# Narrower expert slots, two norms from one set of squares, and two modulation chunks moved into the mixers

**Profiler page.** One profiled execution on the slowest core, in us unless ns is written; L12 is line 12 of the kernel. 1 busy time (PEld: TensorE's weight loads), 2 busy tenths in 40 slices (PEclk: granted clock), 3 DMA queues, 4 the chain that ended last, 5 costly groups with the idle time before them and its releaser, 6 DMA issues. The chain is left out here.

```text
span 1745.4 us, 18889 instructions
## 1 busy us (share of the span) xinstructions
PE 1653.6 (95%) x7420; PEld 1132.2 (65%) x7420; DVE 758.8 (43%) x1458; ACT 428.6 (25%) x690; POOL 20.4 (1%) x23
## 2 busy tenths in 40 slices
PE   3999899999989998999999899999998999899997
PEld 3767743333367676333334688788886778788886
DVE  7766533233147674332331366576632541333301
ACT  4234211111042332111110462322202223322211
POOL 0100000000001000000000000000000000000000
PEclk9999899999999998999999999999999999999999
DMA  9647469999951673799999238577673223233340
GB/s 407 251 187 322 190 250 409 420 422 420 422 196 64 243 311 145 309 407 420 422 420 424 109 142 341 235 296 311 266 308 145 97 97 145 97 145 145 105 160 24
DMA packets 54527, 446.30 MB, mean 256 GB/s; under 512 B 6304, under 2 KB 6304, under 8 KB 6944
## 3 DMA queue, kind: packets, MB, share of 16 engines
q1 hardware_dynamic: 54432, 445.00, 63.3%
HBM read 443.93 MB, written 1.05 MB: 255 GB/s over the span
## 5 line engine op out<-in xcount | busy, mean ns | idle before, releaser
L442 PE MATMUL bank<-normed,weight_ring 128*128 128x256 f32 x1728 | 380.7, 384 | 18.4 <-ACT normed L1856 18.4
L442 PEld LDWEIGHTS bank<-normed,weight_ring 128*128 128x128 f32 x1728 | 332.5, 193 | 66.5 <-DVE normed L1208 20.3
L1245 DVE SCALAR_TENSOR_TENSOR weight_ring<-weight_ring,parameter_table 128x1024 f32<-128x1024 f32 x192 | 237.1, 1279 | 26.7 <-DMA weight_ring<-weights 26.7
L812 PE MATMUL bank<-weight_ring,arena 128*64 128x512 f32 x1024 | 244.3, 601 | 1.7 <-DVE arena L1216 1.7
L1216 DVE COPY arena<-bank 128x512 f32<-128x512 f32 (+3 forms) x136 | 78.8, 580 | 328.9 <-PE bank L735 102.2
L1856 ACT ACTIVATE arena<-bank,parameter_table 128x256 f32<-128x256 f32 (+1 forms) x182 | 101.5, 557 | 414.7 <-PE bank L442 211.3
L1208 DVE SCALAR_TENSOR_TENSOR arena<-bank,parameter_table,arena 128x255 f32<-128x255 f32 (+2 forms) x236 | 113.7, 482 | 185.5 <-ACT arena L1856 179.0
L1860 ACT ACTIVATE arena<-bank 128x512 f32<-128x512 f32 x120 | 71.6, 597 | 435.0 <-PE bank L735 136.1
L514 PE MATMUL bank<-normed,weight_ring 128*128 128x256 f32 (+1 forms) x672 | 154.2, 384 | 0.0
L1165 PE MATMUL bank<-arena,weight_ring 128*128 128x256 f32 x704 | 154.2, 379 | 0.0
L812 PEld LDWEIGHTS bank<-weight_ring,arena 128*64 128x64 f32 x1024 | 65.7, 136 | 128.6 <-issue 128.5
(11 more groups left out here) (156 smaller groups left out, 1381.4 us busy)
## 6 DMA issues: line engine op xcount, KB each, us to landing
weight_ring<-weights SPq DMA_DIRECT2D x310, 1024.0 KB, 10.0
weight_ring<-weights SPq DMA_DIRECT2D x43, 2048.0 KB, 9.2
weight_ring<-weights SPq DMA_DIRECT2D x16, 1408.0 KB, 6.2
parameter_table<-table SPq DMA_DIRECT2D x1, 3679.0 KB, 33.5
residual<-x_t SPq DMA_DIRECT2D x1, 1024.0 KB, 14.1
y_t<-residual SPq DMA_DIRECT2D x4, 256.0 KB, 2.1
parameter_table<-table SPq DMA_DIRECT2D x1, 727.5 KB, 4.1
weight_ring<-weights SPq DMA_DIRECT2D x2, 32.0 KB, 25.5
```

What stands on the lines that cost most here:

```text
L442: ins = pe.matmul(bank[0:width, (m - m0) * T:(m - m0 + 1) * T], w[:, k, m * P:m * P + width], rhs[:, k, :], start=start, stop=(k == nk - 1 ...
L812: ins = pe.matmul(bank[64 * j:64 * j + 64, :], mo.gath[:, half, k, rows:rows + 64], wv[:, 2 * kk + j, :], start=(k == 0), stop=(k == KT - 1))
L1245: vec.scalar_tensor_tensor(out=w, in0=w, scalar=col("one"), in1=row, op0=ALU.mult, op1=ALU.mult, accum_out=mods[:, 4 * j + m:4 * j + m + 1 ...
```

**Starting point.**

| what | value |
|---|---|
| profiled execution, its span | 1747.18 us, 1745.4 us |
| TensorE busy, VectorE busy, ScalarE busy | 1653.6 us (95%), 758.8 us (43%), 428.6 us (25%) |
| transfers within 305 to 436 us (experts, layer 0) | DMA share 1.01, 421 GB/s |
| TensorE busy within 305 to 349 us | 44.00 us of 44.00 us |
| products with 256 columns, line 442 | 1728 in 380.7 us busy |
| modulation passes of VectorE, line 1245 | 192 in 237.1 us busy |

**Reference program.**

```python
for layer in range(2):                                     # first block
    sh_mix, sc_mix, g_mix, sh_ffn, sc_ffn, g_ffn = split(silu(c) @ w_ada[layer] + b_ada[layer], 6)
    x = x + g_mix * token_mixer(rmsnorm(x, norm_mix_g[layer]) * (1 + sc_mix) + sh_mix)
    x = x + g_ffn * hierarchical_moe(rmsnorm(x, norm_ffn_g[layer]) * (1 + sc_ffn) + sh_ffn)
x = rmsnorm(x, final_norm_g)
for i in range(2):                                         # second block: rglru, then gla
    sh_m, sc_m, gt_m, sh_f, sc_f, gt_f = split(silu(c_2) @ ada_w[i] + ada_b[i], 6)
    x = x + gt_m * rmsnorm(mixer_i(rmsnorm(x, g[i, 0]) * (1 + sc_m) + sh_m), g[i, 1])
    x = x + gt_f * rmsnorm(conv_ffn(rmsnorm(x, g[i, 2]) * (1 + sc_f) + sh_f), g[i, 3])
```

**Patch.** Each expert now has 48 slots, laid side by side in `gath`, so the gathering products have 192 columns a half instead of 256. Gate and up still load 64 columns an expert: the 48 slots and 16 that belong to the next one or, at the end, to a strip filled with zeros. Their results stay in steps of 64 rows. The flag is raised from 49 tokens on.

At the seam both norms come from the same squares: the second mean square is a product of the squares with weights (final_g^2 + eps) / 1024 and with eps^2 as its bias, and the second norm reads x before the final norm has scaled it; the final norm's scaling of x follows it.

Each mixer computes chunks 5 to 13, counted through to chunks 0 and 1 of the next layer; chunks 2 and 3 lie beside the pairs 4 and 8. Two half chunks lie between the residual steps at the mixer's end, and the order of the transfers follows.

```diff
-EXPERT_SLOTS = 64
+EXPERT_SLOTS, EXPERT_STEP = 48, 64
+HALF_SLOTS = 4 * EXPERT_SLOTS
+GATHERED = HALF_SLOTS + EXPERT_STEP - EXPERT_SLOTS
-MOE_ADA = (0, 4, 8, 12)
+MOE_ADA = (4, 8)
...
-        beside = {("in", l, "bc"): 4, ("in", l, "tok"): 5, ("in", l, "rg"): 6, ("in", l, "z1"): 7, ("out", l, 1): 8,
-                  ("gate_up", l, 0, 0): 9, ("gate_up", l, 0, 1): 10, ("gate_up", l, 0, 2): 11}
+        beside = {("in", l, "bc"): 4, ("in", l, "tok"): 5, ("in", l, "hg"): 6, ("in", l, "z0"): 7, ("out", l, 0): 8,
+                  ("out", l, 1): 9, ("gate_up", l, 0, 0): 10, ("gate_up", l, 0, 1): 11, ("gate_up", l, 0, 2): 12,
+                  ("gate_up", l, 1, 0): 13}
...
-                        ins = pe.matmul(bank[:, j * T:(j + 1) * T], mo.h_group[:, k * P:(k + 1) * P],
-                                        mo.pick2[:, half * T:(half + 1) * T], start=True, stop=True)
+                        ins = pe.matmul(bank[:, j * T:j * T + HALF_SLOTS], mo.h_group[:, k * P:(k + 1) * P],
+                                        mo.pick2[:, half * HALF_SLOTS:(half + 1) * HALF_SLOTS], start=True, stop=True)
...
-                            rows = q * P + 64 * j
-                            ins = pe.matmul(bank[64 * j:64 * j + 64, :], mo.gath[:, half, k, rows:rows + 64],
+                            rows = (2 * q + j) * EXPERT_SLOTS
+                            ins = pe.matmul(bank[64 * j:64 * j + 64, :], mo.gath[:, half, k, rows:rows + EXPERT_STEP],
...
+                def twice_normed():
+                    pe.wait_ge(*at("final_weights"))
+                    for k in range(KT):
+                        pe.wait_ge(*at("sq", norm, k))
+                        ins = pe.matmul(banks[3][:, 0:T], final[:, k:k + 1].broadcast_to([P, P]), squares[:, k, :],
+                                        start=(k == 0), stop=(k == KT - 1))
+                    ins.then_inc(*PE.tick(("ms", norm + 1, KT - 1)))
...
-                    mean_square(norm, range(KT), banks[2])
+                    if l == DEPTH - 1:
+                        twice_normed()
+                    mean_square(norm, range(KT), banks[5 if l == DEPTH - 1 else 2])
...
-            mean_square(5, range(KT), banks[7])
             rglru()
...
+                later = iter([(i, parts) for i in range(6, 14) for parts in ((0, 1), (2, 3))])
+                def more(n=1):
+                    for _ in range(n):
+                        chunk(*next(later))
...
-                chunk(6, (0, 1))
+                more()
                 decayed(0)
+                more()
                 gmat(2)
-                chunk(6, (2, 3))
+                more()
...
-                chunk(10, (2, 3))
+                more(2)
                 vec.wait_ge(*at("ssd_rstd", l))
...
-                chunk(11)
+                more(2)
...
                             *[("x", norm, g)] * j)
+                    if g in (1, 2):
+                        more()
...
-                    ts(mo.pick2, slots, mo.sent[:, 0:1], None, ALU.is_equal, None)
-                    stt(mo.pick2, slots, mo.sent[:, 1:2], mo.pick2, ALU.is_equal, ALU.add, ("pick2", l, g))
+                    ts(picked, numbers, mo.sent[:, 0:1], None, ALU.is_equal, None)
+                    stt(picked, numbers, mo.sent[:, 1:2], picked, ALU.is_equal, ALU.add, ("pick2", l, g))
...
-                    copy(mo.gath[:, half, 2 * i:2 * i + 2, :], pairs(bank), ("gathered", l, g, half, i))
+                    copy(mo.gath[:, half, 2 * i:2 * i + 2, 0:HALF_SLOTS], pairs(bank)[:, :, 0:HALF_SLOTS], ("gathered", l, g, half, i))
...
+            modulated_norm(5, mod(2), final[:, 8:16], 8, 27)
             vec.wait_ge(*at("rstd", 4))
             for k in range(KT):
-                stt(x[:, k, :], x[:, k, :], col("final_g", k), rstd, ALU.mult, ALU.mult, ("x", 5, k))
-            modulated_norm(5, mod(2), col("norm_g_2", 0, 8), 8, 27)
+                stt(x[:, k, :], x[:, k, :], col("final_g", k), rstd_final, ALU.mult, ALU.mult)
             rglru()
...
-            inverse(4, banks[2])
-            for k in range(KT):
-                square_x(5, k, 1, ("x", 5, k))
-            inverse(5, banks[7])
+            inverse(5, banks[3], "eps_sq")
             shifted(5, mod(2), 0, 27)
+            inverse(4, banks[5], into=rstd_final)
             rglru()
```

More of the change, by code:

```diff
@@ L47 @@
 COLS = {
-    "c": D, "final_g": 8, "zero": 1, "one": 1, "eps": 1,
+    "c": D, "final_g": 8, "zero": 1, "one": 1, "eps": 1, "eps_sq": 1,
     "norm_mix_g": 8 * DEPTH, "norm_ffn_g": 8 * DEPTH, "b_ada": 48 * DEPTH, "b_ada_2": 48 * DEPTH,
@@ L146, in weight_order, with after @@
 def weight_order():
+    def after(l, i):
+        return ("ada", 1, i) if l == 0 else ("ada_2", 0, i)
     out = [("ada", 0, i) for i in range(4)]
@@ L155, in weight_order @@
                 main += [("down", l, 2 * p - 2), ("down", l, 2 * p - 1)]
-        beside = {("in", l, "bc"): 4, ("in", l, "tok"): 5, ("in", l, "rg"): 6, ("in", l, "z1"): 7, ("out", l, 1): 8,
-                  ("gate_up", l, 0, 0): 9, ("gate_up", l, 0, 1): 10, ("gate_up", l, 0, 2): 11}
+        beside = {("in", l, "bc"): 4, ("in", l, "tok"): 5, ("in", l, "hg"): 6, ("in", l, "z0"): 7, ("out", l, 0): 8,
+                  ("out", l, 1): 9, ("gate_up", l, 0, 0): 10, ("gate_up", l, 0, 1): 11, ("gate_up", l, 0, 2): 12,
+                  ("gate_up", l, 1, 0): 13}
         for key in main:
             if key in beside:
[L160 to L163, removed]
+                i = beside[key]
+                out.append(("ada", l, i) if i < 12 else after(l, i - 12))
+            elif key in [("gate_up", l, p, 1) for p in MOE_ADA]:
+                out.append(after(l, 2 + MOE_ADA.index(key[2])))
             out.append(key)
@@ L226, in __init__ @@
         self.h_group = take(D)
-        self.pick2, self.w_pick, self.w_tmp = take(N_SLOTS), take(N_SLOTS), take(N_SLOTS)
+        self.pick2, self.w_pick, self.w_tmp = take(2 * HALF_SLOTS), take(N_SLOTS), take(N_SLOTS)
         self.w_pick_t = take(2, PAIRS, P)
-        self.gath = take(2, KT, 2 * P)
+        self.gath = take(2, KT, GATHERED)
         self.silu, self.hid, self.hid_t = take(FE), take(FE), take(2, P)
@@ L316, in two_stacks_kernel @@
         rstd = sb("rstd", T)[:, :]
+        rstd_final = sb("rstd_final", T)[:, :]
+        final = sb("final_weights", 16)
         squares_flat = sb("squares", KT * T)
@@ L1439, in mixer @@
                 gmat(1)
-                chunk(6, (0, 1))
+                more()
                 decayed(0)
+                more()
                 gmat(2)
-                chunk(6, (2, 3))
+                more()
                 decayed(1)
                 gmat(3)
-                chunk(7, (0, 1))
+                more()
                 decayed(2)
-                chunk(7, (2, 3))
+                more()
                 gmat(4)
@@ L1452, in mixer @@
                 gmat(5)
-                chunk(8, (0, 1))
+                more()
                 gmat(6)
-                chunk(8, (2, 3))
-                chunk(9, (0, 1))
+                more()
+                more()
                 gmat(7)
@@ L1460, in mixer @@
                 head_gated(1)
-                chunk(9, (2, 3))
-                chunk(10, (0, 1))
+                more()
+                more()
                 vec.wait_ge(*at("ssd", l, SSD_HEADS - 1))
@@ L1493, in gathered_experts @@
                 slots = col("slot_no", 0, N_SLOTS)
+                numbers = slots.rearrange("p (e n) -> p e n", n=EXPERT_STEP)[:, :, 0:EXPERT_SLOTS]
+                picked = mo.pick2.rearrange("p (e n) -> p e n", n=EXPERT_SLOTS)
                 def sent(g, bank):
@@ L1536, in chunk @@
                     if p in MOE_ADA:
-                        ada(12 * (l + 1) + MOE_ADA.index(p), parts)
+                        ada(12 * (l + 1) + 2 + MOE_ADA.index(p), parts)
                 sent(0, banks[5])
@@ L1598, in dense_experts @@
                     if e % 2 == 0 and e // 2 in MOE_ADA:
-                        ada(12 * (l + 1) + MOE_ADA.index(e // 2))
+                        ada(12 * (l + 1) + 2 + MOE_ADA.index(e // 2))
             def first_max(dst, src, mx, n, eq, rank, *events):
@@ L1618, in in_group @@
                     tt(mo.by_group[:, b, :, :], groups, eq4[:, b, :].unsqueeze(2).broadcast_to([P, 4, 8]), ALU.mult)
+                fill(mo.gath[:, :, :, HALF_SLOTS:], 0.0)
                 vec.wait_ge(*at("route", l))
@@ L1827, in vector_program @@
                     lower_bounds()
+                    tt(final[:, 0:8], col("final_g", 0, 8), col("final_g", 0, 8), ALU.mult)
+                    ts(final[:, 0:8], final[:, 0:8], EPS, 1.0 / D, ALU.add, ALU.mult, ("final_weights",))
+                    tt(final[:, 8:16], col("final_g", 0, 8), col("norm_g_2", 0, 8), ALU.mult)
                 mixer(l)
@@ L1868, in logs, with inverse @@
                 sc.preload_act_table_set("natural_log_exp_and_others")
-            def inverse(n, bank):
+            def inverse(n, bank, eps="eps", into=rstd):
```

(8 more changed lines are left out.)

**Effect.** Change in run time: -1.2%.

The changed kernel takes 1731.15 us (median of 4 runs, 1729.21 to 1734.18), the kernel before beside it 1752.52 us: a ratio of 0.9877, 95% interval 0.9857 to 0.9898, 21.4 us less. Forecast were 15 us. The profiled execution of the changed kernel took 1734.18 us, with a span of 1732.4 us.

A forecast was written before the change was run, and what follows sets the result against it. The prediction took TensorE's own work, not transfers, to set the experts' pace. It summed 10 us (experts) + 8 (seam) - 3 (mixers) = 15 us saved, giving 1736.5 us, between 1728 and 1745.

The forecast's parts named there:

- the experts, where it forecast 10 us: Experts of both layers: shorter gathering products, 4.5 us a layer, plus shorter selections and evictions, perhaps 0.7 us; together 10 us.
- The seam, 8.1 us forecast: Between the two norms: the second norm's scaling begins at 977.05 instead of 985.20, 8.1 us saved, all on the path.
- Taking two chunks out of the experts pays nothing by itself: Experts: moving two modulation chunks, 4 MB a layer, out of the stage saves nothing by itself, since TensorE sets the pace.
- TensorE waits for no transfer: Experts: TensorE is busy in nearly every slice and waits for none of the transfers, which run at about 421 GB/s.
- The gathering products, 35 ns saved on each: Experts: 128 products a layer go from 256 to 192 columns, each saving 35 ns, 4.5 us a layer.
- the weight load of 190 ns hides most of it: Gathering products: each loads its own weights in 190 ns, hiding most of the 8 us a layer saved by columns.
- products of 4 columns come every 0.21 us: Evidence for the gathering products: 4 columns still take 0.21 us each, 256 columns 0.226 us, so weight loads hide the saving.
- The mixers, 3 us allowed for 8 more passes of VectorE each: Mixers: 8 more VectorE passes of 1.28 us mostly fill idle time; late chunks cost 1.5 us a layer, 3 us in all.
- An expert with more than 48 tokens, the way to slower: Experts: more than 48 tokens sends a layer to the dense arm, 338 us against some 265, about 1810 us; slower 0.05.

**Why the prediction was right, and what it missed.**

The change makes the kernel 21.4 us faster (ratio 0.9877, interval 0.9857 to 0.9898). Two causes were shown. The seam of the two norms gives 7.9 us, measured with the seam changed alone (ratio 0.9955). The other 13.7 us (0.9955 to 0.9877; the ratios are good to 0.0014 and 0.0021) come from narrow slots and moved chunks together, and as far as the runs can tell from neither alone: added to the new seam, narrow slots alone gave 0.9963 and moved chunks alone 0.9945, both within 2 us of the seam alone. The second of these ratios is good only to 0.0025, some 4 us; the traces are sharper. From the first to the last gate-up product the first layer takes 239.3 us before the change, 238.3 us with narrow slots alone, 238.6 us with moved chunks alone and 233.2 us with both; the second layer takes 239.3, 238.2, 238.6 and 234.0 us. The prediction had the direction and a range that holds the time, but 15 us instead of 21: it was right on the seam, about 4 us short in the experts, where it forecast 10 us, and 3 us short in the mixers.

- **The seam, 8.1 us forecast: right.** The second norm begins 7.2 us after the residual steps instead of 15.4; putting the old seam back into the changed kernel moved that by 8.04 us and cost 8.9 us of time.

- **"Taking two chunks out of the experts pays nothing by itself": right by itself, and still the step that missed the mechanism.** Before the change TensorE sets the experts' pace: with the chunks moved and 64 slots kept, a layer takes as long as before. But the transfers stood just behind it. Up to the down products of the last pair but one, a layer's experts need 94 transfers of 1 MB and the four chunks 8 more, and ten of these 102 lie in the buffers when the first gate-up product starts (0 GB/s moved between 224 and 228.5 us). An estimate from the windows: the other 92 (96.5 million bytes) take 229 us at 421 GB/s, and some 9 us more since less is moved at the start (14 GB/s within 228.5 to 232 us, 354 within 230 to 270, 412 within 270 to 310): about 238 us. TensorE reached these down products 240.9 us after the first gate-up product, and there the profile before the change already has a wait of 0.96 us that it puts down to no engine:

```profile
469.40 3.65 PE L835 MATMUL bank<-weight_ring,arena 128*64 128x512 f32 x16 [0.96 <-issue]
```

  With the chunks put back into the changed kernel the gathering products were as short as in it, 26.8 us a layer, and the layer still took 238.3 us: TensorE was idle 5.2 us between 390 and 470 us while the transfers ran at 421 to 422 GB/s. Bringing half of those chunks' bytes, with all of VectorE's passes in place, brought 233.5 us and the changed kernel's ratio (0.9873). So the moved chunks are what let the shorter products count. Undoing them cost 15 us of time; 4 to 5 us a layer of it show between these products, and where the rest lies isn't shown (the two ratios leave some 4.6 us open). That it is 5 us a layer and not the 10 us that 4 MB take at 421 GB/s fits the buffers: of the four transfers taken out of a layer's experts two had been in the buffers before its first product, and the other two take 5.0 us. The prediction read "TensorE waits for no transfer" as slack; the row says only which of the two limits was higher. Its sum treated as separate terms what depends on each other. Its 10 us for the experts were reached only because the change moved both limits, and that was luck: the sum gave the moved chunks no gain, and without them the experts would have gained next to nothing.

  The Trainium skill, "DMA: Bandwidth & Descriptors", section Bandwidth, table Measured, gives 425 GB/s for a load of 16 MB, issued from GpSimd on one core while the pair's other core is idle. The transfers here are issued from SyncE, and still the trace agrees: 421 to 422 GB/s in the windows with a DMA share of 1.01 or 1.02, and no slice of any run's profile above 425 GB/s. So no run shows that the transfers could have gone faster.

- **The gathering products, 35 ns saved on each: sized too low.** They save 54 ns, 0.172 us instead of 0.226, nearly all of the quarter by columns: with 64 slots a layer's are busy 33.6 us, with 48 they are busy 26.8 us. The prediction feared that the weight load of 190 ns hides most of it, and took as proof that products of 4 columns come every 0.21 us. That row lay at 220 to 222 us, where the granted clock was 0.50, the lower of its two levels (1.2 GHz); the run of 256 columns it was compared with began at 224 us, at 1.00 (2.4 GHz). In the windows of the kernel before, the third number from the end is the granted clock:

```profile
220.00:222.00 2.00, 2.00 (x6) 0.97 (x4) 0.00 (x0) 0.18 (x1) 0.00 (x0) 0.50 0.00 0
224.00:226.00 2.00, 2.00 (x10) 1.79 (x10) 0.69 (x1) 0.60 (x1) 0.00 (x0) 1.00 0.00 0
```

  The 12 such products of 225 to 475 us, where the clock was 1.00, are busy 1.5 us, 0.125 us each with the end of a run's last product counted in. Cut to 128 columns, the products still shrank: a layer's are busy 20.4 us. That is 53 ns off a product from 256 to 192 columns and 50 ns from 192 to 128, so down to 192 columns, and nearly down to 128, the columns set the time here and not the loads.

  The Trainium skill, "TensorE: Matmul & The Clock Gate", section Back-to-back issue gap, says that the spacing of products with their own weights is set by load and product together, pipelined. The first run of sixteen of the first layer agrees: 0.226, 0.172 and 0.136 us a product for 256, 192 and 128 columns, so the second cut takes only 36 ns off where the first took 54. Over the whole layer, most of it runs of four, the cuts take off 53 and 50 ns, so little of the load's share shows there.

- **The mixers, 3 us allowed for 8 more passes of VectorE each: nothing.** The first mixer takes 176.07 us before and after; VectorE is 9.8 us busier in it, and behind the two half chunks between the residual steps at its end it still waits 0.71 us for TensorE. The second takes 171.25 us before and 171.43 us in the changed kernel with only the old seam put back, which has the moved chunks.

- **An expert with more than 48 tokens, the way to slower: didn't come.** Both layers run the gathering arm in the profile after: its products of 192 columns stand there 256 times.

**What to carry to other kernels.**

An engine that never waits for transfers is no proof that transfers have room: where their rate is already at its top over the whole stage, count bytes over rate against the engine's time before a shorter computation is priced, and move both limits. Bringing fewer bytes, with all computation left in, tells a limit by transfers from one by the engine that works on them. Two rows are compared for a price only at the same granted clock.

**What the runs showed that was not expected.**

The same stage can meet a reduced clock in one profile and not in another. In the profile after, TensorE was busy 3.54 and 2.83 of 4 us within 549 to 557 us, and the granted clock then was 0.80 and 0.77 from 553 to 561 us; the second mixer took 173.06 us. The same mixer in the changed kernel with only the old seam put back took 171.43 us, and no window of 4 us in the middle of it shows a clock below 1.00. The windows view after (stretch and length; busy us of TensorE, of its weight loads, VectorE, ScalarE, GpSimd; granted clock, DMA share, GB/s):

```profile
549.00:553.00 4.00, 3.54 (x16) 2.78 (x16) 3.65 (x8) 0.00 (x1) 0.00 (x0) 1.00 0.00 0
553.00:557.00 4.00, 2.83 (x21) 2.36 (x22) 3.30 (x8) 0.72 (x1) 0.00 (x0) 0.80 0.00 0
557.00:561.00 4.00, 4.00 (x19) 3.16 (x19) 2.28 (x4) 0.30 (x1) 0.00 (x0) 0.77 0.00 0
```

Before the change, a lull as deep (2.38 of 4 us within 557 to 561 us) stood in the same mixer, and the clock stayed at 1.00 from 553 to 569 us. So one profile against one profile, 13.0 us here, is a poor measure of a difference of 21.4 us; stretches that hold no such dip are better.
